# Probabilities scaled on GpSimd, attention steps reordered, and GLA gate logits in one bf16 pass

## The diff under test

`sums` does its eight VectorE scalings of the probabilities as one GpSimd product with a broadcast operand, and it is recorded ahead of `scores` in a round; the small buffer of a block is split in two, so that the exponentials and the sums use another one. The low-rank gate input is no longer projected by matmuls of its own in the transposed layout: its 16 columns ride in the weight slot of the values, VectorE splits the result into three bf16 pieces (kept in 96 columns as repeated blocks), and a transpose of each value tile puts them into `glrS`. The second gate factor is split in the same way into `w2S`, once in the first half, and reloaded from a DRAM tensor in the second. The gate logits are then one bf16 matmul with 96 rows, in place of an fp32 one with 17, and the bias is added at the evacuation. Values and keys get a weight slot each, and the gates of GLA head 0 start after the second key head instead of the third, with one step in every two ticks.

```diff
-    w2b_d = din("w2b", [17, 1024])
+    w2r = din("w2r", [96, 1024])
+    w2m_d = din("w2m", [128, 4])
+    gb_d = din("gb", [128, 8])
+    w2d = nc.dram_tensor("w2d", [96, 1024], BF16, kind="Internal").ap()
...
+    gbias = alloc("gbias", [8], F32, at=544)
+    w2m = alloc("w2m", [4], F32, at=576)
-    glrw = alloc("glrw", [KC, 16], BF16)
...
-    a_sm = [alloc("a_sm", [8, 8], F32, at=c + 4 * KB + 256 * j) for j in range(4)]
+    a_sm = [alloc("a_sm", [2, 8], F32, at=c + 4 * KB + 256 * j) for j in range(4)]
+    a_sd = [alloc("a_sd", [5, 8], F32, at=c + 5 * KB + 256 * j) for j in range(4)]
...
-    w2b = alloc("w2b", [1024], F32, at=M0 + 64 * KB)
-    glrT = alloc("glrT", [HT], F32, at=M0 + 68 * KB)
+    w2S = alloc("w2S", [HT], BF16, at=M0 + 64 * KB)
+    glrS = alloc("glrS", [HT], BF16, at=M0 + 66 * KB)
+    gst = [alloc("gst", [96], BF16, at=M0 + 68 * KB + 256 * j) for j in range(2)]
+    gr = [alloc("gr", [2, 64], F32, at=M0 + 69 * KB + 512 * j) for j in range(2)]
+    wt = [alloc("wt", [HT], F32, at=M0 + 48 * KB + 4 * KB * j) for j in range(2)]
+    wp = [alloc("wp", [HT], BF16, at=M0 + 56 * KB + 2 * KB * j) for j in range(3)]
...
                 except StopIteration:
                     par.remove(gen)
 
+    def spaced(gen):
+        for _ in gen:
+            yield
+            yield
+
     def sleep(n):
         for _ in range(n):
             yield
...
     copy("dve", trip.ap, cst_tmp.ap[:, 2, :], cst_tmp.all, ["trip"])
     copy("dve", triq.ap, cst_tmp.ap[:, 3, :], cst_tmp.all, ["triq"])
     memset("dve", pconst.ap[:, 0:1], -0.5, ["pconst"])
+    S.op("sp", lambda e: e.dma_start(out=gbias.ap, in_=gb_d), writes=["gbias"], dma=True, chan="c4")
+    S.op("sp", lambda e: e.dma_start(out=w2m.ap, in_=w2m_d), writes=["w2m"], dma=True, chan="c5")
 
 
     for half in range(2):
-        wlist.append(full(0, w_in_v, O_AK))
+        wlist.append([((lambda d: d[:, :, 0:256]), w_in_v[:, :, O_AV:O_AV + 256]),
+                      ((lambda d: d[:, :, 256:272]), w_in_v[:, :, O_GLR:O_GLR + 16])])
+        wlist.append(full(0, w_in_v, O_AK, 256))
         for kvh in range(4):
             wlist.append(full(0, w_in_v, O_AQ + kvh * 512))
             wlist.append(full(0, w_in_v, O_GA + kvh * 512))
...
         evac(b)
 
 
-    def kv_stage(half, tb, slot):
+    def glr_tr(t):
+        yield
+        b = bank("s")
+        st_ = gst[t % 2]
+        S.op("pe", lambda e: e.transpose(out=trview(b)[0:96, 0, :], in_=st_.ap, identity=identb.ap),
+             reads=st_.all + ["identb"], writes=[("ps", b)])
+        copy("act", glrS.ap[0:96, t * 128:(t + 1) * 128], trview(b)[0:96, 0, :], [("ps", b)],
+             glrS.f(t * 128, (t + 1) * 128))
+        yield
+
+    def w2_split():
+        w = [q.ap[0:96, :] for q in wt]
+        p = [q.ap[0:96, :] for q in wp]
+        spdma(w[0], w2r, [], wt[0].all, "w2r")
+        yield
+        yield
+        copy("dve", p[0], w[0], wt[0].all, wp[0].all)
+        tt("dve", w[1], w[0], p[0], ALU.subtract, wt[0].all + wp[0].all, wt[1].all)
+        yield
+        copy("dve", p[1], w[1], wt[1].all, wp[1].all)
+        tt("dve", w[0], w[1], p[1], ALU.subtract, wt[1].all + wp[1].all, wt[0].all)
+        yield
+        copy("dve", p[2], w[0], wt[0].all, wp[2].all)
+        o = w2S.ap[0:96, :]
+        ts("dve", o, p[0], w2m.ap[0:96, 0:1], None, ALU.mult, None, wp[0].all + ["w2m"], w2S.all)
+        yield
+        for j in (1, 2):
+            stt(o, p[j], w2m.ap[0:96, j:j + 1], o, ALU.mult, ALU.add, wp[j].all + ["w2m"] + w2S.all, w2S.all)
+        spdma(w2d, o, w2S.all, ["w2d"], "w2d")
+        yield
+
+    def kv_stage(half, tb, vslot, slot):
         for t in range(tb * 4, tb * 4 + 4):
             def evv(b, t=t):
-                copy("act" if t % 2 else "dve", vT.ap[:, t, :], ps[b][:, 0:256], [("ps", b)], vT.k(t, t + 1))
-            grp_tok(slot, 256, 256, t, evv)
+                copy("act", vT.ap[:, t, :], ps[b][:, 0:256], [("ps", b)], vT.k(t, t + 1))
+                st_, r_ = gst[t % 2], gr[t % 2]
+                z = ps[b][:, 256:272]
+                copy("dve", st_.ap[:, 0:48].rearrange("p (a b) -> p a b", a=3),
+                     z.unsqueeze(1).to_broadcast([128, 3, 16]), [("ps", b)], st_.all)
+                tt("dve", r_.ap[:, 0, 0:16], z, st_.ap[:, 0:16], ALU.subtract, [("ps", b)] + st_.all, r_.all)
+                copy("dve", st_.ap[:, 48:80].rearrange("p (a b) -> p a b", a=2),
+                     r_.ap[:, 0, 0:16].unsqueeze(1).to_broadcast([128, 2, 16]), r_.all, st_.all)
+                tt("dve", r_.ap[:, 1, 0:16], r_.ap[:, 0, 0:16], st_.ap[:, 48:64], ALU.subtract, r_.all + st_.all,
+                   r_.all)
+                copy("dve", st_.ap[:, 80:96], r_.ap[:, 1, 0:16], r_.all, st_.all)
+                par.append(glr_tr(t))
+            grp_tok(vslot, 0, 272, t, evv)
             tick()
         for kp in range(2):
             def evk(b, kp=kp):
...
                              ps[b][a * 64:a * 64 + 64, :], [("ps", b)], kT[kk].f(tb * 512, (tb + 1) * 512))
             grp_feat(slot, kp * 128, 128, tb, evk)
             tick()
-        b = bank("m")
-        mm([(ps[b][0:16, :], glrw.ap[:, k, :], X.ap[:, k, tb * 512:(tb + 1) * 512], k == 0, k == KC - 1)
-            for k in range(KC)], ["glrw"] + XTB[tb], [("ps", b)])
-        copy("act", glrT.ap[0:16, tb * 512:(tb + 1) * 512], ps[b][0:16, :], [("ps", b)],
-             glrT.f(tb * 512, (tb + 1) * 512))
-        tick()
 
     def proj_unit(u, slots):
         kvh, tb = u
...
                                                   op=ALU.max), reads=a_sel.all, writes=sm.all)
             stt(sm.ap[:, 1, :], sm.ap[:, 0, :], -0.125, nsink.ap[:, kvh * 8:(kvh + 1) * 8], ALU.mult, ALU.min,
                 sm.all + nsink.all, sm.all)
+            sd_ = a_sd[i % 4]
+            tt("dve", sd_.ap[:, 0, :], sink.ap[:, kvh * 8:(kvh + 1) * 8], sm.ap[:, 1, :], ALU.add, ["sink"] + sm.all,
+               sd_.all)
 
         def exps(i):
-            kvh, tb, n = blocks[i]
-            sm = a_sm[i % 4]
+            sm, sd_ = a_sm[i % 4], a_sd[i % 4]
             P = a_P[i % 2]
             for h in range(8):
                 act(P.ap[:, h, :], a_sel.ap[:, h, :], AF.Exp, a_sel.k(h, h + 1) + sm.all, P.k(h, h + 1), scale=0.125,
                     bias=sm.ap[:, 1, h:h + 1])
-            tt("dve", sm.ap[:, 2, :], sink.ap[:, kvh * 8:(kvh + 1) * 8], sm.ap[:, 1, :], ALU.add, ["sink"] + sm.all,
-               sm.all)
-            act(sm.ap[:, 3, :], sm.ap[:, 2, :], AF.Exp, sm.all, sm.all)
+            act(sd_.ap[:, 1, :], sd_.ap[:, 0, :], AF.Exp, sd_.all, sd_.all)
 
         def sums(i):
-            sm, P = a_sm[i % 4], a_P[i % 2]
-            S.op("dve", lambda e: e.tensor_reduce(out=sm.ap[:, 4, :], in_=P.ap, axis=mybir.AxisListType.X,
-                                                  op=ALU.add), reads=P.all, writes=sm.all)
-            tt("dve", sm.ap[:, 5, :], sm.ap[:, 4, :], sm.ap[:, 3, :], ALU.add, sm.all, sm.all)
-            S.op("dve", lambda e: e.reciprocal(out=sm.ap[:, 6, :], in_=sm.ap[:, 5, :]), reads=sm.all, writes=sm.all)
-            for h in range(8):
-                ts("dve", P.ap[:, h, :], P.ap[:, h, :], sm.ap[:, 6, h:h + 1], None, ALU.mult, None,
-                   P.k(h, h + 1) + sm.all, P.k(h, h + 1))
+            sd_, P = a_sd[i % 4], a_P[i % 2]
+            S.op("dve", lambda e: e.tensor_reduce(out=sd_.ap[:, 2, :], in_=P.ap, axis=mybir.AxisListType.X,
+                                                  op=ALU.add), reads=P.all, writes=sd_.all)
+            tt("dve", sd_.ap[:, 3, :], sd_.ap[:, 2, :], sd_.ap[:, 1, :], ALU.add, sd_.all, sd_.all)
+            S.op("dve", lambda e: e.reciprocal(out=sd_.ap[:, 4, :], in_=sd_.ap[:, 3, :]), reads=sd_.all,
+                 writes=sd_.all)
+            tt("pool", P.ap, P.ap, sd_.ap[:, 4, :].unsqueeze(2).to_broadcast([128, 8, 128]), ALU.mult, P.all + sd_.all,
+               P.all)
 
         tp = ps[7][:, :].bitcast(BF16).rearrange("p (a b) -> p a b", a=8)
 
...
         for i in range(N + 2):
             if 0 <= i - 2:
                 trans(i - 2)
+            if 0 <= i - 1 < N:
+                sums(i - 1)
             if i < N:
                 scores(i)
-            if 0 <= i - 1 < N:
-                sums(i - 1)
             yield
             if i < N:
                 exps(i)
...
     def gates_pre(h, tb):
         for dk in range(2):
             b = bank(gbank[0])
-            mm([(ps[b][:, :], w2b.ap[0:17, h * 256 + dk * 128:h * 256 + (dk + 1) * 128],
-                 glrT.ap[0:17, tb * 512:(tb + 1) * 512], True, True)], w2b.all + glrT.f(tb * 512, (tb + 1) * 512),
+            mm([(ps[b][:, :], w2S.ap[0:96, h * 256 + dk * 128:h * 256 + (dk + 1) * 128],
+                 glrS.ap[0:96, tb * 512:(tb + 1) * 512], True, True)], w2S.all + glrS.f(tb * 512, (tb + 1) * 512),
                [("ps", b)])
-            ts("dve", gm_.ap[:, dk, :], ps[b][:, :], 0.0, None, ALU.min, None, [("ps", b)], gm_.k(dk, dk + 1))
```

(45 more changed lines are left out.)

## The computation

```python
u = rmsnorm(h, norm1_w)
proj = u @ w_in
aq, ak, av, gq, gk, gv, g_lr, g_r, gate_a, gate_b = jnp.split(proj, offs, axis=-1)

# causal window of 128, one sink logit per head in the softmax's denominator
s = jnp.where(mask, einsum('bnqhgd,bnkhd->bhgnqk', qb, kk) * 64 ** -0.5, -1e30)
p = softmax(concatenate([s, sink], -1))[..., :-1]
attn_o = einsum('bhgnqk,bnkhd->bnqhgd', p, vv)

gate_logit = g_lr @ gla_gate_w2 + gla_gate_b      # (T,16) @ (16,1024)
log_a = log_sigmoid(gate_logit) / 16
gla_o = rmsnorm(gla(gq, gk, gv, log_a), gla_norm_w) * silu(g_r)
merged = sigmoid(gate_a) * attn_o + sigmoid(gate_b) * gla_o
h = h + merged @ w_out
v2 = rmsnorm(h, norm2_w)
h = h + (silu(v2 @ w_ffn_gate) * (v2 @ w_ffn_up)) @ w_ffn_down
out = rmsnorm(h, final_norm_w)
```

## The kernel as it stood

| What | Value |
|---|---|
| Time, median of 3 runs | 3913.21 us (3912.02 to 3915.14) |
| The profiled execution's own time | 3903.27 us |
| Its span on the slowest core | 3901.7 us |
| TensorE matmuls busy | 3760.2 us, 96% of the span |
| VectorE, ScalarE, GpSimd busy | 32%, 25%, 16% |
| Granted TensorE clock, mean of the span | 0.988 |
| One projection group, 16 matmuls of 128x512, at 196.47 us | 3.63 us |
| Distance from one attention block to the next, at 200 us | 9.35 us |
| The eight scalings of the probabilities of a block, VectorE | 1.39 us |
| GpSimd product of 128x512 bf16 (`g_rs`, 64 of them) | 1237 ns each |

### Its profile

The page is one execution under the profiler, slowest core; times in us unless marked ns, Lnnn a source line. Parts: engine busy times, 40 slices in busy tenths (PEclk is TensorE's granted clock), DMA queues, the critical chain, the costliest instruction groups (busy, mean ns, idle before and its releaser), DMA issues.

```text
span 3901.7 us, 50458 instructions; the slowest of 8 cores (3890.7 to 3901.7 us)
## 1 busy us (share of the span) xinstructions
PE 3760.2 (96%) x18768; PEld 1728.8 (44%) x18768; DVE 1263.4 (32%) x2353; ACT 969.5 (25%) x2008; POOL 627.0 (16%) x689
## 2 busy tenths in 40 slices
PE   5998899999999999999999988999999999999998
PEld 3443344444444444444454433444444444444443
DVE  3577644433400001111117875344323111110003
ACT  2455334323300000011115454334232000000000
POOL 1110143333100000000000101343321101000000
PEclk9999999999999999999999999999999999999999
DMA  9334343467966666478663421642599887754565
GB/s 145 57 50 59 44 71 49 65 108 129 193 75 77 76 76 80 66 125 148 121 104 58 71 46 33 92 71 37 88 169 162 129 126 117 122 74 71 114 114 160
DMA packets 419639, 368.15 MB, mean 94 GB/s; under 512 B 11298, under 2 KB 371746, under 8 KB 419268
## 3 DMA queue, kind: packets, MB, share of 16 engines
q0 software_dynamic: 367664, 268.51, 50.3%
q1 hardware_dynamic: 51732, 96.40, 9.1%
HBM read 586.19 MB, written 47.19 MB: 162 GB/s over the span
## 4 chain that ended last, share of the span: by engine, by line
PE 82%; DVE 10%; DMA 3%; ACT 2%; issue 2%; DVEq 0%; POOL 0%; ACTq 0%; POOLq 0%
PE ps L359 71%; PE psS L359 9%; DVE a_sel L611 2%; DVE a_P L375 2%; DVE a_sm L614 2%; DVE a_sm L632 2%; ACT a_sel L364 1%; DMA wsl<-w_d 1%; DMA xn<-x 1%; PE ps L649 1%; DVE mT L367 1%; DMA xnr<-x 1%; PE psS L488 1%; DVE a_sm L367 0%; DVE a_sm L635 0%
## 5 line engine op out<-in xcount | busy, mean ns | idle before, releaser
L359 PE MATMUL ps<-X,wsl 128*128 128x512 bf16 x8832 | 1948.8, 381 | 8.4 <-ACT gl L364 5.7
L359 PEld LDWEIGHTS ps<-X,wsl 128*128 128x128 bf16 x8832 | 855.5, 98 | 1062.1 <-issue 65.6
L359 PE MATMUL ps<-wsl,X 128*128 128x512 bf16 (+1 forms) x3328 | 724.2, 374 | 5.3 <-DMA wsl<-w_in 5.3
L359 PEld LDWEIGHTS ps<-wsl,X 128*128 128x128 bf16 x3328 | 322.5, 99 | 369.7 <-issue 29.3
L367 DVE TENSOR_TENSOR ffT<-ps,silu 128x512 bf16<-128x512 f32 x176 | 121.7, 692 | 1051.3 <-PE ps L359 1051.3
L364 ACT ACTIVATE silu<-ps 128x512 bf16<-128x512 f32 x176 | 105.2, 597 | 1101.7 <-PE ps L359 1101.7
L359 PE MATMUL ps<-wsl,ffT 128*128 128x512 bf16 x1584 | 352.8, 381 | 6.9 <-DMA wsl<-w_d 6.9
L359 PE MATMUL psS<-wsl,ffT 128*128 128x512 bf16 x1232 | 275.1, 381 | 0.0
L359 PEld LDWEIGHTS ps<-wsl,ffT 128*128 128x128 bf16 x1584 | 154.7, 98 | 191.4 <-issue 11.1
L359 PE MATMUL ps<-wsl,mT 128*128 128x512 bf16 x1024 | 224.6, 379 | 0.0
L340 POOL DMA_DIRECT2D wsl<-w_g x44 | 51.2, 1163 | 954.7 <-PE ps L359 954.5
(11 more groups left out here) (157 smaller groups left out, 2498.1 us busy)
## 6 DMA issues: line engine op xcount, KB each, us to landing
wsl<-w_in POOLq DMA_DIRECT2D x42, 2048.0 KB, 19.9
wsl<-w_g POOLq DMA_DIRECT2D x44, 1024.0 KB, 12.4
wsl<-w_u POOLq DMA_DIRECT2D x44, 1024.0 KB, 16.9
wsl<-w_d POOLq DMA_DIRECT2D x16, 1920.0 KB, 16.1
hsl<-hd SPq DMA_DIRECT2D x96, 256.0 KB, 6.5
wsl<-w_in POOLq DMA_DIRECT2D x16, 1024.0 KB, 12.5
hw<-x SPq DMA_DIRECT2D x64, 256.0 KB, 9.1
wsl<-w_out POOLq DMA_DIRECT2D x8, 2048.0 KB, 23.1
```

The lines of the kernel that those rows point to most:

```text
L359: ins = e.matmul(o_, lhsT=l_, rhs=r_, start=s0, stop=s1)
```

## Forecast, written ahead of the run

The prediction took TensorE, busy 96% of the span, to bound the kernel. Its terms, 55 + 27 + 11 + 17 - 4 = 106 us saved, gave 3807 us, range 3770 to 3845.

## Timing with the edit

The kernel now needs 2.3% less time.

The changed kernel takes 3823.88 us, the median of 4 executions, against 3912.88 us before. The ratio is 0.9767, with a 95% interval of 0.975 to 0.9784, so 84 to 98 us were saved.

The account below looks back on a forecast made before the run.

Parts of the forecast that it names:

- 55 us of waits: Attention stage of each half: of TensorE's 63.5 us wait before the transposes of the probabilities, 55 us would go.
- 17 us at its ends: Ends of both attention stages: spreading the gates and freeing VectorE should return 17 us lost to idling and lowered clock.
- The removal of the low-rank projection, less what it adds: Four projection groups of 3.63 us become 16 value-matmul columns and 16 small transposes: 11 us saved; all additions cost 4 us.
- the 27: Gate passes on TensorE: 64 fp32 passes of 0.64 to 0.69 us become some 0.23 us as bf16, saving 27 us.
- the eight scalings stood in the way: VectorE's order in attention: scalings, 1.39 us a block, precede the mT product; GpSimd does them in an estimated 2.5 us.
- the order as a small delay that does no harm: Sums ahead in each attention block: exponentials start 1 to 1.5 us later but end before the next block needs them.
- the accumulator product about 2 us earlier: VectorE's mT product in attention comes about 2 us earlier, against a usual wait near 0.5 us a block.
- the spreading and to a freer VectorE: Attention ends, where gates crowd VectorE into few steps: spreading them and freeing VectorE should return 17 us, clock loss included.
- The clock, which the prediction named here: Ends of both attention stages: granted clock of 0.93 and 0.91, a loss counted with idling in the 17 us term.
- The key load: Second half: a key load of its own, issued only some 14 us before needed; within the 4 us of added costs.

## Review

### Why the prediction was right, and where it was not

The prediction said 3807 us, 3770 to 3845, and faster; the kernel took 3823.88 us, 89 us less than before instead of 106.

**Main cause.** The saving is made in the attention, where it was looked for: the two attention stages shrank by 68.4 us, the four GLA heads of each half by 21.7 us together, and the rest gave nothing. The attention part alone (GpSimd product, sums ahead of the scores, two small buffers) shortened the attention by 34.3 and 33.4 us, as much as the whole change, and the kernel by 1.64%. Blocks of attention fell from 9.4 to 8.7 us because VectorE's product with the attention's accumulator (`mT`, the accumulator product), which frees the PSUM bank that the next transposes need, now ends before TensorE is through with its projection group; in a block that the trace shows, it ended 0.8 us ahead of the transposes. TensorE's wait for it fell from 63.5 to 20.6 us.

**Where the missing 17 us are.** By the prediction's terms the attention should have given 55 us of waits, 17 us at its ends and, for the eight of the 32 gate matmuls that lie in it, 7 us: 79 us, and it gave 68. The removal of the low-rank projection, less what it adds, should have given 7 us and by the stage lengths cost 2. The second of these terms failed outright; in the first the sizes were off. The two come to 20 us, and the GLA gave 2 us more than its share of the 27.

**The mechanism was only half named.** The prediction held that the eight scalings stood in the way. But with them moved to GpSimd and nothing else changed, blocks took 9.9 us and the kernel 0.5% more than before: VectorE's small sink addition (128x8, the sink logit less the block's maximum), with two inputs in SBUF, then met GpSimd's 1.9 us product and took 1.07 us instead of 0.17, with the accumulator product behind it. With the sums recorded first, the two no longer meet, but the exponentials start later (by 1.0 us in the blocks shown, as the prediction said), and in one small buffer the sink addition has to wait for them: blocks took 10.3 us. Only with the second buffer as well did they take 8.7 us. With order and buffers but the scalings left on VectorE they took 9.1 us. So the product and the second buffer are shown to be needed. No run had those two without the new order, so that the order is needed too is argued, not shown: in the old order the sums end 2.3 us ahead of the next transposes (211.77 and 214.10 us in the kernel before), in blocks 0.7 us shorter that would be 1.6 us, and GpSimd's product takes 1.9. The prediction had the order as a small delay that does no harm, and left the buffers out; it came out right because the change has all three, and in that it had luck.

**55 of the 63.5 us of waits was too much.** From the start of a projection group to the transposes it is 0.70 us less than before, which over 64 blocks is 45 us, an estimate; the recorded waits fell by less, by 42.9 us with 5.6 us of new waits for GpSimd's product against it. The prediction had the accumulator product about 2 us earlier; against the transposes before it, it starts 1.6 us earlier (8.52 us behind them before, 6.95 us after). Of the waits before, 21.6 us lay between 320 and 450 us of the span, where the gate steps of the first half are. Such waits were counted here, and again in the term for the ends of the attention stages.

**The gates: 27 us, right in size, with luck in the working.** The prediction took 64 passes from 0.64 to 0.69 us each to 0.23 us. There are only 32 bf16 matmuls, and a pair of the fp32 ones held TensorE for 1.05 us, not for 1.3: the two slips cancel. The matmuls went from 1.05 to 0.22 us each; 32 of them are 26.6 us. The 24 in the GLA stages, worth 19.9 us, show there as 21.7 us. The 6.6 us of the eight in the attention stages don't show: with the attention part alone, and so with the fp32 matmuls, these stages are as long as with the whole change (587 and 586 us).

**The 17 us for the ends of the attention: right in size, for a part of its reasons.** What the blocks with gate steps in them took above the others, their excess, fell from 19 to 11 us in a half, 18 us in both by the median of the cores. It was put down to the spreading and to a freer VectorE. The second did it: with the old gate schedule and the attention part alone the excess was 10 us. Spreading is worth 1 to 3 us a half in the changed kernel, by the run with the old schedule, and it did harm where VectorE was not freed: all of the change but its attention part had an excess of 32 us, attention stages longer by 14.8 and 14.1 us, and no gain on the whole (ratio 1.0029). The clock, which the prediction named here, did return something: TensorE spent 47 us of the attention stages at the lower of its two levels (1.2 of 2.4 GHz) before and 29 us after, which at half speed is 9 us. But the stages of values and keys lost 6 us in the same way, with 22 us at the lower level instead of 10.

**The low-rank projection: 11 us less 4, that is 7, and it gave -2.** This is the term that failed. Four groups of 3.63 us are gone, but the stages they were in took 83.4 and 66.3 us before and take 88.8 and 67.1 us now. In the first half the kernel is bounded there by the tiles of x. The first value matmul starts 4.2 us earlier, and the time is waited out at the next tile: TensorE idles 8.2 us where it idled 4.1, and the transposes of that tile start at 48.0 us instead of 46.8. The tile comes 0.7 us later to ScalarE (43.4 instead of 42.7 us), and VectorE's splitting of the low-rank columns, 1.3 us, stands ahead of its scaling of the tile. The removed work stood ahead of another such wait: the transposes behind it start at 68.3 us before and at 67.8 us after, and TensorE idles 4.7 us in front of them before and 6.3 us after. The clock falls behind these waits, to 19 us at the lower level in this stage instead of 10. So the attention starts at 120.6 us, where it started at 120.2 us, by the median of the cores. In the second half an address is shared. The timeline of the kernel after:

```profile
...
1956.45 0.26 ACT L392 COPY glrS<-psS 96x128 bf16<-96x128 bf16 x1 [5.76 <-DMA hd<-hsl]
...
1957.08 0.21 DVE L394 CAST gst<-ps 128x48 bf16<-128x48 f32 x1 [4.96 <-ACT vT L392]
...
1958.56 0.31 PE L547 MATMUL psS<-identb,gst 128*96 128x128 bf16 x1 [4.15 <-DVE gst L394]
...
```

ScalarE's first copy into `glrS` waits 5.76 us for a store of the FFN stage, since `glrS` begins inside the region of one of that stage's output buffers. The copies of the values and VectorE's splitting stand behind it, and TensorE idles for 4.15 us; the clock falls behind that too, and the next 16 matmuls take 4.89 us instead of 3.62. The wider value matmuls (two lots of 32 are recorded with 3.87 us each, against 7.15 us for the 64 of before), the small transposes and a few shorter waits take the rest. All this is read from the traces; no run moved the buffer, or had the low-rank part of the change alone.

**The key load** that was feared came in time: TensorE waited 2.0 us for loads of `w_in` in all.

### What to carry to other kernels

An operation that another engine waits for is bounded by everything in front of it in its own queue, and by what those operations wait for: before moving one of them away, look which dependency holds the next one. Here GpSimd's product alone made the kernel slower, and so did the product with the new order; with the second buffer the same two gave the gain. Side work that is put between the steps of a pipeline belongs, by the trace of the run that had it without a freed VectorE, where its first reader's queue is empty; no run tested another place. And work taken off TensorE pays where TensorE has no waits (the gate matmuls in the GLA stages, 21.7 us), and not where a tile, a DMA or a buffer ends the next wait (the low-rank projection, nothing).

### What the runs showed of the hardware that was not expected

A VectorE operation with two SBUF inputs that starts beside a GpSimd operation was held in these traces until that one had ended. In the kernel with GpSimd's product alone the sink addition (128x8) took 1074 ns in the median, against 168 ns in the changed kernel, where it does not meet GpSimd, and it ended within 0.01 us of GpSimd's product. In the changed kernel itself a small two-input operation took 0.45 us instead of 0.17 and ended with GpSimd's `a_sg` (211.70 against 211.69 us). Larger ones as well: on core 1 of the changed kernel, six of the `g_rs<-g_tmp,g_rs` operations started beside a GpSimd operation and took 1.66 us, ending 0.55 us behind it, the other 58 took 0.69 us; the kernel before has the same six. Operations with one input from PSUM were not held: 13 `a_pp` products started beside a GpSimd operation and took 0.68 us, like the rest. The Trainium skill, SBUF — State Buffer, section "Who interferes with whom", says that a VectorE instruction with two SBUF inputs contends with a GpSimd instruction that reads SBUF; the traces agree, with these numbers.

A matmul's recorded duration is not what it costs: bf16 gate matmuls are recorded with 381 ns and the next one starts 0.22 us later, fp32 ones with 0.64 us a record and 1.05 us for a pair.

TensorE's clock fell to its lower level behind waits of 4 to 5 us, and the work behind them then took longer: 1.01 us instead of 0.61 for eight transposes and 5.54 us instead of 3.63 for a projection group behind a wait of 4.84 us, 4.89 us instead of 3.62 for 16 matmuls behind one of 4.15 us.
